# Expert biases of a mixture-of-experts block as whole-array fp32r products

## The chip, the cores and the metric

One NeuronCore of one Trainium2 chip. The metric is the device time of one execution, in microseconds.

## The reference

One encoder block in float32 on 256 tokens of width 1024: two kinds of attention, then a feed-forward layer with 32 experts, of which each token takes four. The part that matters here:

```python
h = rms_norm(x, g_ffn_pre[l]) * (1 + scale_f) + shift_f
logits = xf @ w_router + b_router                  # 256 x 32
top_vals, top_idx = lax.top_k(logits, TOP_K)       # 4 of 32
gates = jax.nn.softmax(top_vals, axis=-1)
...
def expert_block(args):
    xblk, e = args
    hcat = xblk @ w1[e] + b1[e]                    # 1024 -> 2048, b1: 32 x 2048
    return clamped_swiglu(hcat) @ w2[e] + b2[e]    # 1024 -> 1024
...
out = jnp.zeros((T, D), h.dtype).at[buf_tok].add(yb * buf_g[:, None])
x = x + gate_f * rms_norm(y, g_ffn_post[l])
```

## The kernel before

The front (attention, router) ends near 400 us; then the 32 experts run, two to a turn of a hardware loop, the first two and last two outside it. The weights of one expert are 12 units of 1 MiB (8 of w1, 4 of w2) that SyncE streams from HBM into a ring of 12 slots; a slot is loaded again when TensorE has used it. An expert's tokens are gathered by products with a selection matrix into groups of at most 64; when an expert has more than 64 tokens, a second group is computed beside the first. The hidden values of a group, 64 tokens by 2048, lie in two PSUM banks of 128 rows: the first half of the rows holds one block of 512 columns, the second half another. TensorE writes b1 into these banks first (a one-hot selector times b1, `start=True`), and the eight units of w1 are added on top in plain fp32, two 64-column tiles of the array side by side. The bias products of expert e+1 begin when ScalarE and VectorE have read the hidden values of expert e, and GpSimd makes the selectors two experts ahead.

Of the kernel before, what the change touches and what calls it, by code (L numbers as in the profile page):

```python
# [19 lines left out]
F32 = mybir.dt.float32  # L20
F32R = mybir.dt.float32r
I32 = mybir.dt.int32
U32 = mybir.dt.uint32
ALU = mybir.AluOpType
ACT = mybir.ActivationFunctionType
AX = mybir.AxisListType.X

P = 128
TT = 2
D = 1024  # L30
KD = D // P
BANK = 512
UNIT = 2048
# [10 lines left out]
NE, TOPK = 32, 4  # L44
EPS = 1e-6
HALF = P // 2
# [10 lines left out]
K = 1024  # L57
# [139 lines left out]
def build(nc, x, c, w_ada, b_ada, g_attn_pre, g_attn_post, w_in, b_gate, na_rpb, q_norm_g, kv_norm_g,  # L197
          w_uq, w_ukv, w_na_up, w_mla_up, w_out, g_ffn_pre, g_ffn_post, w_router, b_router,
          w1, b1, w2, b2, consts, out, full=FULL, half_cap=HALF):
# [19 lines left out]
    with ExitStack() as ctx:  # L219
# [3 lines left out]
        def sem(name):  # L223
            return ctx.enter_context(nc.semaphore(name))
# [18 lines left out]
        def at(name, off, shape, dt=F32):  # L243
            return nc.alloc_sbuf_tensor_at("a_" + name, shape, dt, offset=lo_off + off)

        ident, tri, ones = (con[:, o:o + P] for o in (C_ID, C_TRI, C_ONE))
# [7 lines left out]
        h = at("h", A_H, [P, TT, D])  # L254
# [43 lines left out]
        ys = at("ys", 76 * K, [P, 2, 2, BANK])  # L298
        sel = at("sel", 84 * K, [P, TT, 2, 2, HALF], F32R)
        wsel = at("wsel", 86 * K, [P, TT, 2, 3, HALF])  # L300
        bsel = at("bsel", 89 * K, [NE, 2, HALF])
        scS = at("scS", 89 * K + 512, [P, 2, 2 * TT])
        scW = at("scW", 89 * K + 576, [P, 2, 2 * TT])
        zero = at("zero", 90 * K, [NE, P])
        b1sb = at("b1sb", 92 * K, [NE, UNIT])
        xs_hi = at("xs_hi", A_GATE, [P, TT, KD, P], F32R)
        xs_lo = at("xs_lo", A_GATE + 8 * K, [P, TT, KD, P], F32R)
        wT = at("wT", 124 * K, [P, 2, 2, TT, P])
# [6 lines left out]
        ps = [psum[:, i * BANK:(i + 1) * BANK] for i in range(8)]  # L315
# [8 lines left out]
        bgate_in, b1_in, router_in, b2_in = (sem(n) for n in ("bgate_in", "b1_in", "router_in", "b2_in"))  # L324
# [14 lines left out]
            sem(n) for n in ("nv1", "ex_made", "mask_made", "gate_made", "tabs_made", "fin"))  # L339

        unit_done, bias_made = sem("unit_done"), sem("bias_made")
        sel_made, w_made, scalars_made, pool_m = (sem(n) for n in ("sel_made", "w_made", "scalars_made", "pool_m"))
        gather_full, gather_used = sem("gather_full"), sem("gather_used")
        lin_raw, glu_made, lin_made, sg_made, a1_made, u_made = (
# [99 lines left out]
        def drained(eng, *key):  # L444
            _, _, _, who, count = table[key]
            eng.wait_ge(out_act if who == "act" else out_dve, count)
# [146 lines left out]
        def _(pool):  # L593
# [80 lines left out]
            pool.dma_start(brc[:], b_router.to_broadcast([P, NE])).then_inc(router_in, 16)  # L674
            pool.dma_start(b2sb[:], b2[0]).then_inc(b2_in, 16)
            filled(pool, "up", 1, 1, 1)
            pool.dma_start(b1sb[:], b1[0]).then_inc(b1_in, 16)
            pool.memset(zero[:], 0.0).then_inc(acc_clear, 1)
            pool.wait_ge(x1_made, 2)
            pool.dma_start(saved_x, xt[:]).then_inc(x_saved, 16)  # L680
# [3 lines left out]
            def sweep(r):  # L684

                def apart():

                    pool.nop(nofuse=True)

                def rows(table, E):
                    return table[:, E:E + 2, :] if isinstance(E, int) else table[:, bass.ds(E, 2), :]

                def scalars(dst, E, value):
                    apart()
                    pool.tensor_copy(dst[:], rows(ptab, E)).then_inc(scalars_made, 1)  # L696
                    pool.wait_ge(scalars_made, value)
                    apart()

                slots = iota.rearrange("p (g s) -> p g s", g=2)  # L700

                def selection(E, n, value):

                    if not (isinstance(E, int) and E == 0 and not r):
                        pool.wait_ge(gather_full, r * 2 * PAIRS + 2 * n)
                    scalars(scS, E, value)
                    for tt in range(TT):
                        for x in range(2):
                            ins = pool.tensor_scalar(sel[:, tt, :, x], slots, scS[:, x, tt:tt + 1], None, ALU.is_equal)
                    ins.then_inc(sel_made, 1)  # L710

                def weights(E, n, value):

                    if not (isinstance(E, int) and E == 0 and not r):
                        pool.wait_ge(shares_full, r * PAIRS + n)
                    scalars(scW, E, value)
                    for tt in range(TT):
                        for x in range(2):
                            ins = pool.tensor_scalar(wsel[:, tt, :, x], slots, scW[:, x, tt:tt + 1], scW[:, x, TT + tt:TT + tt + 1], ALU.is_equal, ALU.mult)
                    ins.then_inc(pool_m, 1)  # L720
                    pool.wait_ge(pool_m, r * PAIRS + n + 1)
                    apart()
                    pool.tensor_copy(wsel[:, :, :, 2], wsel[:, :, :, 0]).then_inc(w_made, 1)
                    pool.wait_ge(w_made, r * PAIRS + n + 1)

                def bias_row(e, b):

                    apart()
                    one = ident[0:NE, e:e + 1] if isinstance(e, int) else ident[0:NE, bass.ds(e, 1)]  # L730
                    pool.tensor_copy(bsel[:, b], one.to_broadcast([NE, HALF])).then_inc(bias_made, 1)

                if r == 0:
                    pool.wait_ge(tabs_made, 1)
                else:
                    pool.wait_ge(tabs_made, 2)
                    pool.wait_ge(unit_done, UNITS)
                first_scalar = r * 2 * PAIRS
                selection(0, 0, first_scalar + 1)
                bias_row(0, 0)  # L740
                bias_row(1, 1)
                weights(0, 0, first_scalar + 2)

                def step(e, b):

                    if not (isinstance(e, int) and e + 2 >= NE):
                        pool.wait_ge(unit_done, r * UNITS + (1 if first_step(e) else unit_no(e - 1, 0) + 1))
                        bias_row(e + 2, b)
                    n = (e - b) // 2 + 1 if isinstance(e, int) else pair_of["i"] + 1
                    if b == 0 and not (isinstance(e, int) and e + 2 >= NE):  # L750
                        selection(e + 2, n, first_scalar + 2 * n + 1)
                    if b == 1 and not last(e):
                        weights(e + 1, n, first_scalar + 2 * n + 2)

                over_experts_i(pool, step, pair_of)
# [6 lines left out]
        def _(act):  # L762
# [17 lines left out]
            for half in range(2):  # L780
                b = take(act, "act", "mod", 0, half)
# [12 lines left out]
            for tt in range(TT):  # L794
                b = take(act, "act", "lat", tt, 1)
# [13 lines left out]
            for name, dst in (("q", qT), ("k", kT)):  # L809
# [3 lines left out]
                for cc in range(4):  # L813
                    b = take(act, "act", name, cc)
                    act.activation(dst[:, cc, :], b[:, 0:TT * P], ACT.Copy).then_inc(out_act, 1)
            make_hi(act, "v", 1)
            for tt in range(TT):
                b = take(act, "act", "ckT", tt)
                act.activation(cT[:, 3:5, tt * P:(tt + 1) * P], b[:, 0:2 * P].rearrange("p (c t) -> p c t", c=2), ACT.Copy).then_inc(out_act, 1)
            for tt in range(TT):  # L820
                for half in range(2):
                    b = take(act, "act", "ukv", tt, half)
# [4 lines left out]
            for tt in range(TT):  # L827
                for g in range(2):
                    b = take(act, "act", "mqT", tt, g)
# [14 lines left out]
            for n in range(16):  # L844
                if n >= 2:
                    act.wait_ge(pv, n - 1)
                b = take(act, "act", "pT", n)
# [5 lines left out]
                if MOD_AFTER.get(n) == 3:  # L853
                    for half in range(2):
                        b = take(act, "act", "mod", 3, half)
# [28 lines left out]
            for tt in range(TT):  # L884
                b = take(act, "act", "h2T", tt, 0)
                act.activation(h2T[:, 0:4, tt * P:(tt + 1) * P], b[:].rearrange("p (c t) -> p c t", c=4), ACT.Copy).then_inc(out_act, 1)

            act.wait_ge(h2_made, 2)
            for tt in range(TT):
                act.activation(xs_hi[:, tt], h[:, tt, :].rearrange("p (q k) -> p k q", k=KD), ACT.Copy).then_inc(xhi_made, 1)  # L890
# [4 lines left out]
            for tt in range(TT):  # L895
                for half in range(2):
                    b = take(act, "act", "b2", tt, half)
# [70 lines left out]
        def _(dve):  # L968
# [76 lines left out]
            for tt in range(TT):  # L1045
                b = take(dve, "dve", "lat", tt, 0)
# [5 lines left out]
            for i in range(NA_H * 6 * GRID // BANK):  # L1052
                b = take(dve, "dve", "tab", i)
# [13 lines left out]
            for tt in range(TT):  # L1067
                b = take(dve, "dve", "v", tt)
                dve.tensor_copy(v_na[:, tt], b[:]).then_inc(out_dve, 1)
            for tt in range(TT):  # L1070
                b = take(dve, "dve", "cqT", tt)
                dve.tensor_copy(cT[:, 0:3, tt * P:(tt + 1) * P], b[:, 0:3 * P].rearrange("p (c t) -> p c t", c=3)).then_inc(out_dve, 1)
            for tt in range(TT):
                for half in range(2):
                    b = take(dve, "dve", "uq", tt, half)
                    dve.tensor_copy(qm[:, tt, half * 384:(half + 1) * 384], b[:, 0:384]).then_inc(out_dve, 1)
            for tt in range(TT):
                for g in range(2):
                    b = take(dve, "dve", "mkT", tt, g)
# [24 lines left out]
            for n in range(16):  # L1104
# [3 lines left out]
                if n % 4 == 3:  # L1108
# [3 lines left out]
                    b = take(dve, "dve", "o", a)  # L1112
                    dve.tensor_tensor(o_sb[:, a].rearrange("p (h d) -> p h d", d=64), b[:].rearrange("p (h d) -> p h d", d=64),
                                      linv[:, 8 * a:8 * a + 8].unsqueeze(2).to_broadcast([P, 8, 64]), ALU.mult).then_inc(out_dve, 1)
                if n % 4 == 2:
                    if n == 2:
                        dve.wait_ge(bgate_in, 16 * TT)
                    for tt in range(TT):
                        b = take(dve, "dve", "gate", n // 4, tt)
                        g = gates[:, tt, (n // 4) * BANK:(n // 4 + 1) * BANK]  # L1120
# [12 lines left out]
            for br in range(2):  # L1133
                make_lo(dve, "up", 1, br)
                for tt in range(TT):
                    for half in range(2):
                        b = take(dve, "dve", "up", br, tt, half)
# [20 lines left out]
            for tt in range(TT):  # L1158
                for half in range(2):
                    where = slice(half * BANK, (half + 1) * BANK)  # L1160
                    b = take(dve, "dve", "y", tt, half)
# [57 lines left out]
            for tt in range(TT):  # L1219
                dve.wait_ge(xhi_made, tt + 1)  # L1220
                dve.tensor_tensor(xs_lo[:, tt], h[:, tt, :].rearrange("p (q k) -> p k q", k=KD), xs_hi[:, tt].bitcast(F32), ALU.subtract).then_inc(xlo_made, 1)
            drained(dve, "b2", 1, 1)

            pair_of = {"i": None}
# [67 lines left out]
        def _(pe):  # L1292
# [226 lines left out]

            pair_of = {"i": None}  # L1520

            pe.wait_ge(b1_in, 16)
            pe.wait_ge(acc_clear, 7)

            def sweep(r):
# [32 lines left out]
                def bias(e, x, count):  # L1558
                    pe.wait_ge(bias_made, r * NE + e + 1)

                    def products(g):
                        for c in range(4):
                            h = c % 2
                            pe.matmul(ps[2 * g + c // 2][h * HALF:(h + 1) * HALF], bsel[:, x], b1sb[:, c * BANK:(c + 1) * BANK],  # L1564
                                      start=True, stop=False, skip_group_check=True)

                    many(count, lambda: products(1))
                    products(0)
# [191 lines left out]
```

## Time and profile before

| what | value |
|---|---|
| time, median of 3 (lowest to highest) | 1513.8 us (1513.77 to 1515.16) |
| the profiled execution: time, span in the profile | 1514.95 us, 1513.2 us |
| TensorE matmul busy | 1354.3 us, 90% of the span, 6162 instructions |
| TensorE weight load busy | 625.0 us, 41% |
| VectorE, ScalarE, GpSimd busy | 445.3, 305.8, 188.8 us |
| DMA | 469.89 MB, mean 311 GB/s |
| chain that ended last | TensorE 86%, VectorE 5%, ScalarE 3%, DMA 3%, issue 3% |
| w1 products (L1578) in that chain | 36% |
| w2 products (L1592) in that chain | 17% |
| bias products (L1564) in that chain | 5% |

```text
span 1513.2 us, 17290 instructions
## 1 busy us (share of the span) xinstructions
PE 1354.3 (90%) x6162; PEld 625.0 (41%) x6163; DVE 445.3 (29%) x485; ACT 305.8 (20%) x406; POOL 188.8 (12%) x290
## 2 busy tenths in 40 slices
PE   0499977885789999999999999999999999999995
PEld 0386656674333434343434343333333333343431
DVE  2653677656022112212121212222221222011223
ACT  1143232433111111111111111211211112011112
POOL 4022233201201010110101010101101101010000
PEclk9599787896789999999999999999999999999998
DMA  9745455546489888998888899999999999767892
GB/s 272 281 143 182 153 196 192 202 146 264 156 332 421 347 328 324 369 366 333 320 359 320 308 350 373 423 415 422 422 418 422 422 418 389 300 254 284 316 399 78
DMA packets 77141, 469.89 MB, mean 311 GB/s; under 512 B 7920, under 2 KB 8064, under 8 KB 27408
## 3 DMA queue, kind: packets, MB, share of 16 engines
q1 hardware_dynamic: 74432, 460.10, 78.5%
q0 software_dynamic: 2672, 9.28, 1.9%
q8 instruction: 25, 0.41, 0.1%
q14 instruction: 12, 0.10, 0.0%
HBM read 466.73 MB, written 2.62 MB: 310 GB/s over the span
## 4 chain that ended last, share of the span: by engine, by line
PE 86%; DVE 5%; ACT 3%; DMA 3%; issue 3%; SPq 0%; DVEq 0%; ACTq 0%
PE bank L1578 36%; PE bank L1592 17%; PE bank L1334 9%; PE bank L1550 5%; PE bank L1564 5%; PE bank L1636 5%; DMA t_ring<-in_w_ada 3%; PE bank L1607 1%; PE bank L1454 1%; DVE a_acc L989 1%; ACT t_ring_lo L418 1%; PE bank L1430 1%; PE bank L1620 1%; DVE t_nmx L1100 1%; PE bank L1389 1%
## 5 line engine op out<-in xcount | busy, mean ns | idle before, releaser
L1578 PE MATMUL bank<-a_more_ring,a_tok 128*64 128x512 f32 x1152 | 289.1, 651 | 0.0
L1578 PE MATMUL bank<-t_ring,a_tok 128*64 128x512 f32 x1216 | 268.4, 596 | 0.0
L1592 PE MATMUL bank<-t_ring,a_uT 128*64 128x512 f32 x1152 | 253.2, 593 | 0.7
L1249 DVE TENSOR_SCALAR a_glu<-bank 128x512 f32<-128x512 f32 x64 | 41.8, 689 | 489.6 <-PE bank L1578 489.6
L1578 PEld LDWEIGHTS bank<-a_more_ring,a_tok 128*64 128x64 f32 x1152 | 83.7, 149 | 186.4 <-issue 186.2
L1578 PEld LDWEIGHTS bank<-t_ring,a_tok 128*64 128x64 f32 x1216 | 87.6, 138 | 176.4 <-issue 176.4
L934 ACT ACTIVATE a_lin<-bank 128x512 f32<-128x512 f32 x64 | 38.2, 597 | 599.1 <-PE bank L1578 593.6
L1592 PEld LDWEIGHTS bank<-t_ring,a_uT 128*64 128x64 f32 x1152 | 82.1, 137 | 157.5 <-issue 156.7
L1564 PE MATMUL bank<-a_b1sb,a_bsel 32*64 32x512 f32 x296 | 81.8, 680 | 25.5 <-issue 23.4
L1237 DVE TENSOR_TENSOR a_out_acc<-bank,a_out_acc 128x1024 f32<-128x1024 f32 x32 | 37.7, 1220 | 218.6 <-PE bank L1640 218.6
L1334 PE MATMUL bank<-t_ring_lo,a_hT 128*128 128x512 f32 (+1 forms) x288 | 93.7, 405 | 3.5 <-DVE a_mT_lo L1038 1.8
L1232 DVE COPY a_ys<-bank 64x1024 f32<-64x1024 f32 x32 | 39.3, 1228 | 179.4 <-PE bank L1592 179.4
L1636 PE MATMUL bank<-a_ys,a_wT 128*128 128x512 f32 x168 | 76.3, 602 | 1.4 <-ACT a_ys L918 1.4
L696 POOL COPY a_scW<-t_ptab 128x8 f32 (+1 forms) x16 | 3.0, 190 | 597.2 <-PE bank L1620 597.2
L918 ACT ACTIVATE a_ys<-bank 64x1024 f32<-64x1024 f32 x32 | 32.6, 1017 | 202.9 <-PE bank L1592 202.9
L989 DVE SCALAR_TENSOR_TENSOR a_acc<-t_ring,t_st,a_acc 128x1024 f32<-128x1024 f32 x48 | 65.7, 1369 | 24.4 <-DMA t_ring<-in_w_ada 23.4
L1550 PE MATMUL bank<-a_sel,a_xs_hi 128*128 128x128 f32 x336 | 67.6, 284 | 1.8 <-issue 1.8
L1550 PE MATMUL bank<-a_sel,a_xs_lo 128*128 128x128 f32 x336 | 66.9, 282 | 0.0
L1334 PEld LDWEIGHTS bank<-t_ring_lo,a_hT 128*128 128x128 f32 x288 | 57.9, 205 | 15.8 <-DVE a_mT_lo L1038 2.1
L1300 PE MATMUL bank<-a_acc,t_con 128*128 128x512 f32 x24 | 15.1, 761 | 50.9 <-DVE a_acc L989 50.9
L1550 PEld LDWEIGHTS bank<-a_sel,a_xs_hi 128*128 128x128 f32 x336 | 52.8, 198 | 15.6 <-issue 15.6
L418 ACT ACTIVATE t_ring_lo<-t_ring 128x2048 fp32r<-128x2048 f32 (+2 forms) x25 | 46.8, 1879 | 52.8 <-PE bank L1334 38.6
(212 smaller groups left out, 1256.1 us busy)
## 6 DMA issues: line engine op xcount, KB each, us to landing
t_ring<-in_w SPq DMA_DIRECT2D x256, 1024.0 KB, 9.2
a_more_ring<-in_w SPq DMA_DIRECT2D x128, 1024.0 KB, 7.3
t_ring<-in_w_ada SPq DMA_DIRECT2D x24, 1024.0 KB, 5.2
t_ring<-in_w_in SPq DMA_DIRECT2D x14, 1024.0 KB, 5.3
t_ring<-in_w_out SPq DMA_DIRECT2D x4, 1024.0 KB, 4.8
a_gates<-in_b_gate POOLq DMA_DIRECT2D x2, 1024.0 KB, 26.4
t_ring<-in_w_na_up SPq DMA_DIRECT2D x2, 1024.0 KB, 4.9
t_ring<-in_w_mla_up SPq DMA_DIRECT2D x2, 1024.0 KB, 4.8
```

The source lines that it names most:

```text
L418: act.activation(hi_of(*name)[:, 0:n], unit_at(*name)[:, 0:n], ACT.Copy).then_inc(front_hi, 1)
L934: act.activation(lin[:, g].rearrange("p (j k q) -> p j k q", j=2, k=2), pairs[:, 1, g], ACT.Copy).then_inc(lin_raw, 1)
L989: ins = dve.scalar_tensor_tensor(acc[:, i % 2], src[:, q], st[:, 16 + k:17 + k], acc[:, i % 2], ALU.mult, ALU.add)
L1232: dve.tensor_copy(ys[HALF:P, :, b], psum[HALF:P, 4 * BANK:6 * BANK].rearrange("p (g n) -> p g n", g=2)).then_inc(ys_dve, 1)
L1237: ins = dve.tensor_tensor(out_acc[:, tt], psum[:, (4 + 2 * tt) * BANK:(6 + 2 * tt) * BANK], out_acc[:, tt], ALU.add)
L1249: dve.tensor_scalar(glu[:, g].rearrange("p (j k q) -> p j k q", j=2, k=2), pairs[:, 0, g], LIMIT, None, ALU.min).then_inc(glu_made, 1)
L1334: last_product = pe.matmul(b, lhs, rhs, start=(whole[0] and which == 0 and i == 0 and part == 0), stop=(whole[1] and which == 1 and i == c ...
L1550: ins = pe.matmul(target[:, cc * P:(cc + 1) * P], src[:, tt, k], sel[:, tt, g].rearrange("p x s -> p (x s)"), start=(i == 0 and tt == 0), ...
L1564: pe.matmul(ps[2 * g + c // 2][h * HALF:(h + 1) * HALF], bsel[:, x], b1sb[:, c * BANK:(c + 1) * BANK], start=True, stop=False, skip_group_ ...
L1578: ins = pe.matmul(ps[2 * g + c // 2][h * HALF:(h + 1) * HALF], tok[:, g, k, x], w[:, c * BANK:(c + 1) * BANK], start=False, stop=(k == KD ...
L1592: ins = pe.matmul(ps[4 + g][rows * HALF:(rows + 1) * HALF], uT[:, g, 2 * (blk // 2) + k, blk % 2], w[:, k, part * BANK:(part + 1) * BANK], ...
L1636: pe.matmul(ps[4 + 2 * tt + part][:], wT[:, g, part, tt], ys[:, g, part], start=(g == 0), stop=True, skip_group_check=True)
```

## The change

b1 is laid out over all 128 rows instead of 32: rows 0 to 31 hold the first block of 512 columns of each bank for each expert, rows 32 to 63 the second block, and rows 64 to 127 the same two blocks again. ScalarE rounds all of it to fp32r; VectorE then puts the remainder (raw minus rounded) in rows 64 to 127. The selector of an expert becomes 128x128: GpSimd copies one column (the rows of this expert) and multiplies a fixed 0/1 pattern by it, which sends the first blocks to the first 64 tokens' rows of the bank and the second to the other 64. Two fp32r products of 128 rows by 512 columns for a group take the place of four plain fp32 products of 32 rows.

```diff
-        bsel = at("bsel", 89 * K, [NE, 2, HALF])
-        b1sb = at("b1sb", 92 * K, [NE, UNIT])
+        bsel = at("bsel", 89 * K, [P, 2, P], F32R)
+        pick = at("pick", 90 * K + 128, [P, 1])
+        which_e = at("which_e", 90 * K + 256, [P, NE])
+        which_h = at("which_h", 91 * K, [P, P])
+        b1raw = at("b1raw", 92 * K, [P, 2, BANK])
+        b1r = at("b1r", 96 * K, [P, 2, BANK], F32R)
...
-            pool.dma_start(b1sb[:], b1[0]).then_inc(b1_in, 16)
+            b1_v = b1[0].rearrange("e (j h c) -> h e j c", h=2, c=BANK)
+            for part in range(4):
+                rows = slice(part * NE, (part + 1) * NE)
+                pool.dma_start(b1raw[rows], b1_v[part % 2]).then_inc(b1_in, 16)
+                pool.tensor_copy(which_e[rows], ident[rows, rows]).then_inc(which_made, 1)
+                pool.wait_ge(which_made, part + 1)
+            pool.memset(which_h[:], 0.0).then_inc(which_made, 1)
+            pool.wait_ge(which_made, 5)
+            for part in range(4):
+                rows = slice(part * NE, (part + 1) * NE)
+                pool.memset(which_h[rows, (part % 2) * HALF:(part % 2 + 1) * HALF], 1.0).then_inc(which_made, 1)
+                pool.wait_ge(which_made, part + 6)
...
                 def bias_row(e, b):
+                    if not (isinstance(e, int) and e == 0 and not r):
+                        pool.wait_ge(bias_made, r * NE + e)
                     apart()
-                    one = ident[0:NE, e:e + 1] if isinstance(e, int) else ident[0:NE, bass.ds(e, 1)]
-                    pool.tensor_copy(bsel[:, b], one.to_broadcast([NE, HALF])).then_inc(bias_made, 1)
+                    one = which_e[:, e:e + 1] if isinstance(e, int) else which_e[:, bass.ds(e, 1)]
+                    pool.tensor_copy(pick[:], one).then_inc(pick_made, 1)
+                    pool.wait_ge(pick_made, r * NE + e + 1)
+                    apart()
+                    pool.tensor_scalar(bsel[:, b], which_h[:], pick[:], None, ALU.mult).then_inc(bias_made, 1)
...
+            act.wait_ge(b1_in, 16 * 4)
+            act.activation(b1r[:], b1raw[:], ACT.Copy).then_inc(b1_hi, 1)
             act.wait_ge(h2_made, 2)
...
+            dve.wait_ge(b1_hi, 1)
+            dve.tensor_tensor(b1r[HALF:P], b1raw[HALF:P], b1r[HALF:P].bitcast(F32), ALU.subtract).then_inc(b1_lo, 1)
             drained(dve, "b2", 1, 1)
...
-            pe.wait_ge(b1_in, 16)
+            pe.wait_ge(b1_lo, 1)
...
                     def products(g):
-                        for c in range(4):
-                            h = c % 2
-                            pe.matmul(ps[2 * g + c // 2][h * HALF:(h + 1) * HALF], bsel[:, x], b1sb[:, c * BANK:(c + 1) * BANK],
-                                      start=True, stop=False, skip_group_check=True)
+                        for j in range(2):
+                            pe.matmul(ps[2 * g + j][:], bsel[:, x], b1r[:, j], start=True, stop=False, skip_group_check=True)
```

## Rows read from the trace of the kernel before

**Rows 1.** The page: costliest groups of instructions, and DMA issues with us to landing

```profile
L1564 PE MATMUL bank<-a_b1sb,a_bsel 32*64 32x512 f32 x296 | 81.8, 680 | 25.5 <-issue 23.4
...
L1334 PE MATMUL bank<-t_ring_lo,a_hT 128*128 128x512 f32 (+1 forms) x288 | 93.7, 405 | 3.5 <-DVE a_mT_lo L1038 1.8
...
t_ring<-in_w SPq DMA_DIRECT2D x256, 1024.0 KB, 9.2
```

**Rows 2.** Chain that ended last, by time: start us, us, what

```profile
982.83 2.78 PE bank L1564 x8
...
1017.59 1.86 PE bank L1564 x8
...
1043.41 1.93 PE bank L1564 x8
...
1102.29 2.77 PE bank L1564 x8
```

**Rows 3.** Windows: stretch, busy us of PE, PEld, DVE, ACT, POOL, clock, DMA share, GB/s

```profile
1050.00:1125.00 75.00, 73.01 (x324) 26.60 (x320) 16.07 (x16) 11.32 (x13) 6.67 (x13) 0.95 1.01 419
```

More of the change, by code:

```diff
@@ L300, in build @@
         wsel = at("wsel", 86 * K, [P, TT, 2, 3, HALF])
-        bsel = at("bsel", 89 * K, [NE, 2, HALF])
-        scS = at("scS", 89 * K + 512, [P, 2, 2 * TT])
-        scW = at("scW", 89 * K + 576, [P, 2, 2 * TT])
-        zero = at("zero", 90 * K, [NE, P])
-        b1sb = at("b1sb", 92 * K, [NE, UNIT])
+        bsel = at("bsel", 89 * K, [P, 2, P], F32R)
+        scS = at("scS", 90 * K, [P, 2, 2 * TT])
+        scW = at("scW", 90 * K + 64, [P, 2, 2 * TT])
+        pick = at("pick", 90 * K + 128, [P, 1])
+        which_e = at("which_e", 90 * K + 256, [P, NE])
+        zero = at("zero", 90 * K + 512, [NE, P])
+        which_h = at("which_h", 91 * K, [P, P])
+        b1raw = at("b1raw", 92 * K, [P, 2, BANK])
+        b1r = at("b1r", 96 * K, [P, 2, BANK], F32R)
         xs_hi = at("xs_hi", A_GATE, [P, TT, KD, P], F32R)
@@ L341, in build @@
         unit_done, bias_made = sem("unit_done"), sem("bias_made")
+        b1_hi, b1_lo, pick_made, which_made = (sem(n) for n in ("b1_hi", "b1_lo", "pick_made", "which_made"))
         sel_made, w_made, scalars_made, pool_m = (sem(n) for n in ("sel_made", "w_made", "scalars_made", "pool_m"))
```

## The prediction

> From about 450 us to the end the experts set the time, and TensorE sets their pace, with the weight stream hardly slower. A pair of experts takes 60.6 us from one bias group to the next, the following pair 58.9 us, and nothing on TensorE waits for a landing [rows 2]. At 419 GB/s, with the DMA engines full, the 24 units of a pair (25.2 MB) need 60.1 us [rows 3].
>
> The change takes plain fp32 bias products out of that chain. 296 records are 37 groups of 8 (32 experts, five of them with a second group of tokens), 81.8 us busy [rows 1]. In the chain one group holds 1.86 us at the full clock, and 2.78 us where it starts at the low one after the gap at the head of the loop [rows 2]; that gap stays. In its place come two fp32r products of 512 columns over the whole array; such products took 93.7 us for 288, 0.33 us each, in the front [rows 1]. I take 0.55 us for the pair with its first weight load, so about 1.3 us saved per group, 37 x 1.3 = 48 us. The longer GpSimd work runs an expert ahead and costs nothing; splitting the biases may put 1 us before the experts.
>
> Part of it is not kept. Single experts would run at some 28.5 us while the stream needs 30. A unit lands 9.2 us after its issue [rows 1], so of 12 slots about four are in flight, and the rest cover 12 to 18 us. The 14 experts from 855 to 1285 us want some 20 us of that, so 3 to 8 us come back as waits for landings; the experts with two groups refill the ring. Net 43 us.
>
> The strongest way to the other side: the stream is already the limit through most of the expert stage, the ring is nearly empty, every wait for a landing brings the low clock of rows 2 with it, and the fp32r groups and the split cost a few us: 1517 us.
>
> I predict 1471 us, 8 times in 10 between 1460 and 1489 us; faster by over 0.2% 0.94, within 0.2% 0.03, slower 0.03.

## The result and the profile after

| | before | after |
|---|---|---|
| time, median (lowest to highest), 4 runs each | 1513.91 us (1513.77 to 1515.16) | 1442.2 us (1441.07 to 1444.78) |
| ratio, 95% interval | | 0.9535 (0.9517 to 0.9553) |
| span of the profiled execution | 1513.2 us | 1440.0 us |

The kernel is 71.7 us faster, where 43 us were forecast (1471 us, range 1460 to 1489). The two medians give 0.9526, inside the interval of the ratio; each profile is of one run. The page of the kernel after has the bias products, now L1588, at 1% of the chain, and a new entry in the chain, landings of weights. The part of the page on the chain, the costliest group and the DMA issues:

```profile
PE bank L1601 35%; PE bank L1615 17%; PE bank L1359 10%; PE bank L1575 6%; PE bank L1659 5%; DMA t_ring<-in_w 3%; DMA t_ring<-in_w_ada 3%; PE bank L1588 1%; PE bank L1630 1%; DVE a_acc L1012 1%; PE bank L1479 1%; DVE t_nmx L1123 1%; PE bank L1643 1%; PE bank L1455 1%; ACT t_ring_lo L423 1%
...
L1601 PE MATMUL bank<-t_ring,a_tok 128*64 128x512 f32 x1216 | 268.9, 595 | 2.0 <-DMA t_ring<-in_w 1.9
...
t_ring<-in_w SPq DMA_DIRECT2D x256, 1024.0 KB, 11.0
```

L1601 is the w1 products (L1578 before), L1615 those of w2, L1575 the gather. The weights now take 11.0 us from issue to landing, against 9.2 us in rows 1.

The chain that ended last, kernel after, over one turn of the hardware loop (start us, us, what); it answers to rows 2:

```profile
935.18 1.88 issue
937.06 0.73 PE bank L1588 x2
937.79 3.58 PE bank L1601 x16
...
967.30 0.47 PE bank L1588 x2
967.77 3.58 PE bank L1601 x16
...
989.84 1.88 issue
991.72 0.73 PE bank L1588 x2
```

A bias group takes 0.47 us in the middle of a turn (1.86 us before) and 0.73 us behind the gap at the loop head. The turn takes 991.72 - 937.06 = 54.66 us, against 60.6 and 58.9 us before, turn about. Two bias groups account for only 1.39 + 1.20 = 2.6 us of that. The rest lies behind the gap, most of it in the w1 products. The chain of the kernel before shows the same place in a long turn and in a short one:

```profile
980.95 1.88 issue
982.83 2.78 PE bank L1564 x8
985.61 6.08 PE bank L1578 x16
...
1043.41 1.93 PE bank L1564 x8
1045.34 5.24 PE bank L1578 x16
```

The 16 records of w1 took 6.08 or 5.24 us before and take 3.58 us after, and nothing in them was changed. In the long turn the bias group is slowed as well, by 2.78 - 1.93 = 0.85 us. The windows of both kernels over one loop head show why (stretch, its length, busy us of TensorE, granted clock, DMA share, GB/s). Before:

```profile
980.00:983.00 3.00, 1.12 (x8) 1.00 1.00 415
983.00:984.00 1.00, 1.00 (x6) 0.89 1.00 418
984.00:990.00 6.00, 6.00 (x16) 0.50 1.01 422
990.00:991.00 1.00, 1.00 (x6) 0.70 1.02 426
991.00:995.00 4.00, 4.00 (x12) 1.00 1.00 418
```

After:

```profile
935.00:937.00 2.00, 0.18 (x2) 1.00 1.03 430
937.00:941.00 4.00, 3.94 (x18) 1.00 1.02 424
```

Before, the clock falls from 2.4 to 1.2 GHz (granted 0.50) about a microsecond into the bias products and stays there until 990 us. In the short turn it falls only when they are done: 1.00 up to 1045 us, 0.50 from 1046 to 1048 us. After, behind the same gap, it stays at 2.4 GHz. Twelve turns begin with a gap of over 1.3 us; all 12 had the low clock before, and 3 have it after.

Summed over the execution, this is a large term. For each microsecond from 390 us to the end of the experts, one minus the granted clock, added up, is the time lost to the low clock:

| kernel | us lost | stretches at the low clock | turns with a gap that have it |
|---|---|---|---|
| before | 46.0 | 15 | 12 of 12 |
| after | 13.1 | 6 | 3 of 12 |

Of the difference, 27.3 us lie at the loop heads (32.4 before, 5.1 after) and 3.4 us behind a double bias group (that of an expert with two groups of tokens) at 514 us, which had no gap in front. At the two experts ahead of the loop, before 430 us, 10.2 us were lost before and 7.2 us still are (TensorE waits 6.6 us there in both); the last 0.8 us of the kernel after lie at the very end, where TensorE has finished.

The weight stream took something back. The windows of the kernel after (columns: busy us of TensorE, its weight load, VectorE, ScalarE and GpSimd, clock, DMA share, GB/s); the second row answers to rows 3:

```profile
975.00:1050.00 75.00, 71.11 (x338) 26.84 (x336) 19.39 (x20) 15.49 (x18) 12.64 (x26) 1.00 1.01 422
1050.00:1125.00 75.00, 70.20 (x323) 26.30 (x319) 17.07 (x18) 12.20 (x15) 7.96 (x16) 1.00 1.01 422
1125.00:1200.00 75.00, 69.52 (x343) 29.06 (x342) 17.56 (x19) 15.17 (x18) 7.78 (x15) 0.98 1.01 422
```

and its chain there, with the waits of TensorE from 1050 to 1200 us (engine, line, releaser: us in total, times, longest). Where the chain names a DMA for 24 or 25 us it follows the transfers, and TensorE works through most of that time; what was lost is read from the length of the turns.

```profile
1046.38 0.73 PE bank L1588 x2
...
1076.18 24.34 DMA t_ring<-in_w
...
1105.15 0.73 PE bank L1588 x2
...
1134.95 25.24 DMA t_ring<-in_w
...
1164.81 0.73 PE bank L1588 x2
```

```profile
PE bank L1615 <- DMA t_ring<-in_w: 4.4, 8, 0.6
...
PE bank L1601 <- DMA t_ring<-in_w: 1.9, 4, 0.6
```

From 1046.38 us the turns take 58.77 and 59.66 us instead of 54.66: 4.1 + 5.0 = 9.1 us lost to the stream, which at 422 GB/s needs 59.6 us for the 25.2 MB of a turn. Whole waits for landings make up 6.3 us of them; in the same two turns the records of w1 and w2 are also a little longer.

The sum closes. Bias groups at full clock: 13 of single experts in mid-turn save 1.40 us each, 12 behind a loop head 1.20, three double groups in mid-turn 2.65, two behind a head about 2.4, and the first two experts 2.8 together: 48.2 us. The low clock, by the excess length of the bias and w1 products: 31.8 us (the table's 46.0 - 13.1 = 32.9 us also counts time in which TensorE stood idle). The first bias group starts at 390.05 instead of 392.37 us: 2.3 us. Less 9.1 us for the stream: 73.2 us, the difference of the spans.

### The profile page after: what moved, and what is told of

It is laid out like the page before. It is cut to its first block, busy times and chain, and to the rows that moved or that the text cites. A ratio compares the mean times of both kernels' runs of the same rounds, so it can differ in the third digit from the quotient of the medians.

```text
span 1440.0 us, 16968 instructions
## 1 busy us (share of the span) xinstructions
PE 1272.0 (88%) x5940; PEld 605.7 (42%) x5941; DVE 446.4 (31%) x486; ACT 306.8 (21%) x407; POOL 211.9 (15%) x334
## 4 chain that ended last, share of the span: by engine, by line
PE 82%; DMA 6%; DVE 6%; issue 3%; ACT 3%; SPq 0%; DVEq 0%; ACTq 0%
PE bank L1601 35%; PE bank L1615 17%; PE bank L1359 10%; PE bank L1575 6%; PE bank L1659 5%; DMA t_ring<-in_w 3%; DMA t_ring<-in_w_ada 3%; PE bank L1588 1%; PE bank L1630 1%; DVE a_acc L1012 1%; PE bank L1479 1%; DVE t_nmx L1123 1%; PE bank L1643 1%; PE bank L1455 1%; ACT t_ring_lo L423 1%
## 5 line engine op out<-in xcount | busy, mean ns | idle before, releaser
L1601 PE MATMUL bank<-t_ring,a_tok 128*64 128x512 f32 x1216 | 268.9, 595 | 2.0 <-DMA t_ring<-in_w 1.9
L1601 PE MATMUL bank<-a_more_ring,a_tok 128*64 128x512 f32 x1152 | 268.0, 612 | 0.0
L1615 PE MATMUL bank<-t_ring,a_uT 128*64 128x512 f32 x1152 | 254.6, 594 | 5.2 <-DMA t_ring<-in_w 4.4
L1601 PEld LDWEIGHTS bank<-t_ring,a_tok 128*64 128x64 f32 x1216 | 87.0, 138 | 178.5 <-issue 178.5
L1615 PEld LDWEIGHTS bank<-t_ring,a_uT 128*64 128x64 f32 x1152 | 81.2, 137 | 164.7 <-issue 163.8
L1601 PEld LDWEIGHTS bank<-a_more_ring,a_tok 128*64 128x64 f32 x1152 | 78.9, 140 | 149.6 <-issue 149.4
L1575 PE MATMUL bank<-a_sel,a_xs_hi 128*128 128x128 f32 x336 | 67.7, 284 | 1.8 <-issue 1.8
L1575 PE MATMUL bank<-a_sel,a_xs_lo 128*128 128x128 f32 x336 | 66.8, 281 | 0.0
L1575 PEld LDWEIGHTS bank<-a_sel,a_xs_hi 128*128 128x128 f32 x336 | 52.8, 198 | 15.6 <-issue 15.6
L1575 PEld LDWEIGHTS bank<-a_sel,a_xs_lo 128*128 128x128 f32 x336 | 53.0, 199 | 0.0
```

What stands on the lines that cost most here:

```text
L1575: ins = pe.matmul(target[:, cc * P:(cc + 1) * P], src[:, tt, k], sel[:, tt, g].rearrange("p x s -> p (x s)"), start=(i == 0 and tt == 0), ...
L1601: ins = pe.matmul(ps[2 * g + c // 2][h * HALF:(h + 1) * HALF], tok[:, g, k, x], w[:, c * BANK:(c + 1) * BANK], start=False, stop=(k == KD ...
L1615: ins = pe.matmul(ps[4 + g][rows * HALF:(rows + 1) * HALF], uT[:, g, 2 * (blk // 2) + k, blk % 2], w[:, k, part * BANK:(part + 1) * BANK], ...
```

## The experiments

Theory A: the few rows are to blame, so that 1.9 us of 32-row products beside a gap of 1.9 us bring the low clock. Theory B, its rival: what matters is the length of the bias work behind the gap, or the length of the turn that it gives, whatever the products are. The four kernels ran on one chip, where the kernel before took 1512.04 us (1507.76 to 1515.65, 13 runs). Loop heads and low stretches are counted in one profiled run of each kernel.

### rows128: the plain products, with all rows of the array

```diff
-        b1r = at("b1r", 96 * K, [P, 2, BANK], F32R)
+        b1r = at("b1r", 96 * K, [P, 2, BANK])
...
-                        for j in range(2):
-                            pe.matmul(ps[2 * g + j][:], bsel[:, x], b1r[:, j], start=True, stop=False, skip_group_check=True)
+                        for c in range(4):
+                            j, h = c // 2, c % 2
+                            rows = slice(0, P)
+                            pe.matmul(ps[2 * g + j][h * HALF:(h + 1) * HALF], bsel[rows, x, h * HALF:(h + 1) * HALF], b1r[rows, j],
+                                      start=True, stop=False, skip_group_check=True)
```

The selector `bsel` is plain fp32 too; the remainders are then zero.

> The kernel after, but each bias group is again four plain fp32 products in 64-column tiles, as before, now with all 128 rows of the array in use instead of 32. The bias group should take 1.7 to 1.9 us in the chain, as before the change. Theory A (a product that fills only 32 rows counts little to the clock, so with the 1.9 us gap at the loop head it brings the low clock): the low clock behind the loop heads stays as rare as after (3 of 12 heads with a gap over 1 us, not 12 of 12), and the time is that of before less some 27 us: 1483 to 1490 us. Theory B (length: 1.9 us of gap and 1.9 us of bias work of any kind, or the period of the loop that this gives): low clock behind all heads, 1510 to 1515 us.

Measured: 1478.09 us (1476.57 to 1479.54), ratio 0.9783 (0.9756 to 0.9809). Its chain, at two loop heads and in the middle of a turn:

```profile
956.34 1.89 issue
958.23 3.32 PE bank L1590 x8
961.55 3.75 PE bank L1604 x16
...
991.19 1.87 PE bank L1590 x8
...
1014.98 1.88 issue
1016.86 1.94 PE bank L1590 x8
1018.80 3.43 PE bank L1604 x16
```

The bias group costs the same 1.87 and 1.94 us as before the change, behind the same gap, and yet the kernel is 34 us faster: 3 of 12 heads have the low clock (that at 956 us is one), and 13.6 us are lost to it in all. Theory B, which had low clock behind all heads and at least 1510 us, falls as the main cause. The profiled run is not an exception: the mean granted clock of the four runs is 0.940 to 0.948, against 0.920 to 0.934 in the 13 of the kernel before. The result lies 5 us under the forecast; the first w1 unit takes 3.43 instead of 3.58 us behind these products. An estimate from that is 37 x 0.15 = 5.5 us.

### rows32: everything of the change but the products

The same kernel with `rows = slice(h * NE, (h + 1) * NE)` in place of `slice(0, P)`: 32 rows for each product.

> The kernel after with its layout, its selectors and its extra work on GpSimd, ScalarE and VectorE, but each bias group is four plain fp32 products of 32 rows, as before. Both theories: 1.86 us for a bias group at the full clock, low clock behind all loop heads, 1510 to 1516 us. If everything else in the change mattered, the time would leave that of before (1513.9 us) by more than 3 us.

Measured: 1506.95 us (1503.49 to 1511.77), ratio 0.9963 (0.9947 to 0.998). Its chain at a loop head:

```profile
977.78 1.88 issue
979.66 2.83 PE bank L1590 x8
982.50 6.03 PE bank L1604 x16
```

The low clock is back at 12 of 12 heads, and 43.0 us are lost to it. Between this kernel and the one above, only the number of rows differs: 28.9 us. The time is 3 us under the forecast range and 5.1 us below the kernel before, so by the bound set beforehand (3 us) the rest of the change is not without effect: layout, selectors, the work on the other engines, or the second product of a pair reading other rows than the first. These were not told apart. The profiled run is the slowest of the ten (1511.77 us), and its span is only 3.2 us shorter than before. It has one low stretch fewer: a double bias group near 514 us took 3.58 us here and 4.50 us before, with the w1 products after it 7.02 and 9.44 us.

### four_times: the long bias group in fp32r on the whole array

```diff
-                        for j in range(2):
-                            pe.matmul(ps[2 * g + j][:], bsel[:, x], b1r[:, j], start=True, stop=False, skip_group_check=True)
+                        for _ in range(4):
+                            for j in range(2):
+                                pe.matmul(ps[2 * g + j][:], bsel[:, x], b1r[:, j], start=True, stop=False, skip_group_check=True)
```

> The kernel after with each fp32r bias group issued four times (the same values each time), so that it takes 1.7 to 1.8 us as the plain products did, on the whole array. Theory A: heads keep the full clock as after; 37 groups x 3 x 0.43 us = 48 us on TensorE, and with slower pairs the weight stream is no longer the limit, which gives 9 us back: 1478 to 1486 us. Theory B: low clock behind all heads, 1505 to 1512 us.

Measured: 1487.85 us (1487.42 to 1490.26), ratio 0.9848 (0.9821 to 0.9875). Its chain at two loop heads:

```profile
964.71 1.89 issue
966.60 3.38 PE bank L1589 x8
969.98 3.86 PE bank L1602 x16
...
1023.65 1.88 issue
1025.53 2.11 PE bank L1589 x8
1027.64 3.58 PE bank L1602 x16
```

This lies near theory A, but 2 us above its range, and not as clean: 7 of 12 heads have the low clock, each for one short stretch (7.24 us for bias and first w1 records at 966 us, 5.69 at 1025 us), and 18.9 us are lost to it. So longer work behind the gap, or where the gap falls in time, plays a part too. No landing was waited for, as forecast.

### moved: the 32-row products away from the gap

The kernel before, with only the place of the bias products changed (GpSimd's wait before it rewrites a selector moves along):

```diff
-                                      start=True, stop=False, skip_group_check=True)
+                                      start=False, stop=False, skip_group_check=True)
...
-                                            start=False, stop=(k == KD - 1), skip_group_check=True)
+                                            start=(k == 0), stop=(k == KD - 1), skip_group_check=True)
...
-                        bias(e + 1, 1 - b, following)
                         for j in range(8):
+                            if j == 4:
+                                bias(e + 1, 1 - b, following)
```

> The kernel before with its plain 32-row bias products moved: they are added after the fourth w1 unit of the expert instead of ahead of the first, so that the full products of w1 follow the gap at the loop head. Same work. Theory A: the low clock behind the loop heads goes in most heads, since the gap alone seldom brings it (3 of 12 after the change), and 1.9 us of 32-row products amid full ones don't; 1484 to 1492 us. Theory B: as the 1.9 us of bias work no longer lies beside the gap, the same number, so this run tests only that place and rows act together. If 32-row products bring the low clock by themselves, 1508 us or more.

Measured: 1490.21 us (1489.39 to 1491.71), ratio 0.9862 (0.9835 to 0.9888). Its chain at one loop head:

```profile
1025.66 1.99 issue
1027.66 3.65 PE bank L1578 x16
...
1038.83 1.86 PE bank L1564 x8
1040.70 7.02 PE bank L1578 x32
```

With the same work and a gap of nearly the same length, 3 of 12 heads have the low clock, about 16 us are lost to it in all, and the time falls by 22 us. That is less than the 30 us gained on the clock, as the place costs something: 10.60 us (3.58 and 7.02) for the 48 records of w1 that took 10.45 us in one piece, twice a turn, and 1.99 us of gap instead of 1.88, an estimate of 0.4 us a turn. Two more low stretches lie where there is no gap at all. The chain and the windows (stretch, length, busy us of TensorE, clock, DMA share, GB/s) at the first of them, a bias group of an expert with two groups of tokens:

```profile
524.66 3.68 PE bank L1564 x16
528.35 15.43 PE bank L1578 x64
```

```profile
524.00:526.00 2.00, 2.00 (x12) 1.00 0.87 299
526.00:528.00 2.00, 2.00 (x12) 1.00 0.92 352
528.00:530.00 2.00, 2.00 (x6) 0.50 0.43 160
530.00:532.00 2.00, 2.00 (x8) 0.64 0.06 25
532.00:534.00 2.00, 2.00 (x12) 1.00 0.00 0
```

TensorE is busy all through, yet behind 3.7 us of 32-row products the clock is at 1.2 GHz. So these products can bring it by themselves. They do not always: of the five such double groups of this kernel two were followed by the low clock, of the three without a gap in front in the kernel before one, and in the kernel `rows32` none of three. The forecast had spoken of 1.9 us of 32-row products amid full ones, and behind none of the groups of that length did the clock fall in this kernel.

## Why the prediction missed: the low clock was taken as fixed

The forecast was faster, 1471 us within 1460 to 1489; measured were 1442.2 us. The direction and the first of two gains were right; the second, of some 32 us, was ruled out by one step of the reasoning.

**The main cause of the measured gain.** Two gains add up, and the second is the one that put the time outside the range. First, the bias products themselves are shorter: 1.86 us to 0.47 us for the group of products that writes the bias for up to 64 tokens of an expert, 48 us in all, of which the weight stream took back 9 us. Second, TensorE's clock no longer falls behind most of the loop heads. Twelve turns of the expert loop (two experts each) begin with 1.3 to 1.9 us in which TensorE has nothing to do, and before the change products that use 32 of the 128 rows followed, 1.9 us of them at the full clock. In all 12 turns the clock then fell from 2.4 to 1.2 GHz, and what TensorE did next ran at half speed for a few microseconds: the first 16 records of w1, the first matrix of an expert, took up to 6.08 us instead of 3.58. After the change 3 of 12 turns have it. Of the 46.0 us lost to the low clock 13.1 are left. The number of rows is the main reason: with the bias as plain fp32 products of unchanged length (1.87 us) but all 128 rows in use the kernel took 1478.1 us and lost 13.6 us to the low clock; with the same products on 32 rows 1507.0 us and 43.0 us. That last kernel, which has all of the change but the fast products and the full rows, is 5.1 us below the 1512.0 us of the kernel before on that chip, a smaller gain that no run explains. With the 32-row products merely moved four units of w1 away from the gap, the kernel before went from 1512.0 to 1490.2 us.

**The saving per group and in all: right.** "About 1.3 us saved per group, 37 x 1.3 = 48 us" was the estimate. Measured are 1.40 us in the middle of a turn and 1.20 us behind the gap at the head of the loop, 48.2 us for the 37 groups at the full clock. The Trainium skill (FP8 and Floating Point Precision, TensorE Precision Notes) says that true fp32 goes through the array in four passes; the trace agrees with four passes becoming one, 1.86 to 0.47 us for a group. The remainders cost no time: they lie in rows that had been idle, and plain products took as long on 32 rows as on 128 (1.86 and 1.87 us).

**The gap at the loop head stays, and the low clock with it: the step that failed.** The prediction had the rows for it, a bias group of 2.78 us beside one of 1.86 us, and said that it "starts at the low one after the gap", and that the gap stays. It took the low clock for a consequence of the gap alone, and so for no term of the sum. It misread the rows as well: that group starts at the full clock, which falls about a microsecond into it, and behind a group of 1.93 us, where nothing shows in the bias row itself, the w1 products were slowed all the same (5.24 us instead of 3.58). The gap did stay (1.88 us before and after), and the low clock left 9 of the 12 turns. Had the prediction asked what TensorE did around each low stretch, it would have found that bias products stood before every one of them from 450 us to the end of the experts, and that one of them, at 516 us, had no gap in front. The missing term is 31.8 us (by the excess length of the bias and w1 products), and it turns the forecast of 43 us into 75; the larger loss to the weight stream and the earlier start bring that to the 73.2 us between the spans of the two profiled runs.

**What the weight stream takes back: right in kind, undersized at the margin.** Forecast were 3 to 8 us, in the long run of experts with a single group of tokens, after the slack in the ring of loaded weights was used; measured are 9.1 us, in two turns from 1046 us. Turns of 54.66 us instead of the assumed 57 (two experts at 28.5) used the slack faster: the stream ran at 422 GB/s from about 900 us, and the first turn that lost time began at 1046 us. This also caps what a further shortening of the turns could bring there: 25.2 MB in a turn need 59.6 us at the measured 422 GB/s.

**The work before the experts: no cost seen.** Forecast was 1 us. The first bias group started 2.3 us earlier in the profiled execution. In the other kernels, with the old layout of the biases or the new one, the first products of the first expert start between 389.5 and 392.5 us, so no effect of the change can be told from how executions vary.

**The other side.** The strongest case for a slower kernel, 1517 us, had the stream as the limit through most of the experts and every wait for a landing bringing the low clock. The stream was the limit in two turns, the waits were at most 0.6 us each, 6.3 us together, and only one short low stretch lies behind them, at 1165 us.

**What stays open.** With the whole-array fp32r group issued four times, so that it is about as long as the old one (2.11 us behind a gap at the full clock), 7 of 12 turns had the low clock for one short stretch (18.9 us lost, 1487.9 us). Rows are therefore not all of it: the length of what follows the gap, or the moment at which the gap falls, also counts. No run here separates these two. Nor does one show why double groups of 32-row products are followed by the low clock in some places and not in others, or what the 5.1 us of the rest of the change are.

## What to carry to other kernels

Look at the granted clock in narrow windows before the sum is made, and ask of every low stretch what TensorE did just before: a term at half speed is two terms, the work and the clock, and a change can remove either. A matmul on few rows took the time of a full one here and cost the clock as well, most of all next to a gap, so fill the rows (here with the remainders that fp32r rounding leaves) or put such products amid full ones. When TensorE gets faster, compute the turn that the weight stream allows, since the ring only delays that limit.

## What the runs showed of the hardware

- A plain fp32 group on 32 rows and one on 128 rows take the same time, 1.86 and 1.87 us. The Trainium skill (TensorE: Matmul & The Clock Gate, Why this matters for your kernels) has it that a single product on 32 rows takes as long as on 128, and the traces agree. They differ in what the clock does: 43.0 against 13.6 us lost to its lower level.
- TensorE's clock fell to 1.2 GHz while the engine was busy without a break, behind 3.7 us of 32-row products (at 528 us in the kernel with the bias moved, where the windows show 2.00 us busy of each 2.00). It did so behind two of the five such groups there, and behind none of the three groups of that length on all 128 rows that had no gap in front. A full busy share in the profile did not guarantee the full clock.
- A whole-array fp32r group of two products of 512 columns takes 0.47 us at the full clock, 0.73 us when it comes first after a gap.
- The weight stream held 422 GB/s from 1050 to 1200 us in the kernel after, at a DMA share of 1.01; the kernel before reached the same rate in single windows.
